# Hybrid decoder layer on 8 cores: the depthwise convolution with 64x64 diagonals in four quarters of TensorE's array

## What was changed

The diagonals shrink from 128x128 to 64x64: `diag[j][:, k, :]` now holds, for each of the 128 channels of block j, a row of 64. One tap of two blocks j = 2J and 2J + 1 is four matmuls of 64 rows x 64 columns, one in each quarter of the array: the upper or lower 64 channels (rows i) go to bank `bs[i]`, block c of the pair goes to PSUM partitions 64c to 64c + 63. So two tiles share a pair of blocks: 8, 8, 8 and 7 taps with four matmuls each. The channels in the two banks stand in another order, and the vectors of the convolution and the rows of `w_conv_out` are permuted alike. The prompt's convolution holds banks 0 and 1 now; the attention transpose moves from bank 1 to bank 2, where the attention output lies too, and stands behind the next group's norm transpose. ScalarE evacuates two banks in each odd tile, none in the even ones. Sample convolutions use the same four-quarter form.

```diff
-        diag = [rb(56 * KB + 31 * 256 * j, 31, 128) for j in range(4)]
+        diag = [rb(56 * KB + 31 * 128 * j, 31, 64) for j in range(4)]
+        ident64 = rf(72 * KB, 64)
...
-            def conv_part(G, j, b, lo, hi):
+            def conv_part(G, J, bs, lo, hi):
                 if lo == 0:
-                    pe.wait_ge(*u_ready.at(G.name, j))
-                    take(b)
...
+                    for c in range(2):
+                        pe.wait_ge(*u_ready.at(G.name, 2 * J + c))
+                        take(bs[c])
...
                 for k in range(lo, hi):
-                    if G.kind == "p":
-                        ins = pe.matmul(bank(b), lhsT=diag[j][:, k, :], rhs=UB[:, j, k:k + 512], start=(k == 0), stop=(k == 30))
...
+                    for i in range(2):
+                        for c in range(2):
+                            j, rows, cols = 2 * J + c, slice(64 * i, 64 * i + 64), slice(64 * c, 64 * c + 64)
+                            if G.kind == "p":
+                                ins = pe.matmul(bank(bs[i])[cols, :], lhsT=diag[j][rows, k, :], rhs=UB[rows, j, k:k + 512], start=(k == 0), stop=(k == 30))
...
                 def att_T(u):
                     pe.wait_ge(*pn_ready.at(G.name, u))
-                    take(1)
-                    pb = bank(1).bitcast(BF16)
+                    take(2)
+                    pb = bank(2).bitcast(BF16)
...
-                    held[1] = pT_ready.at(G.name, u)
+                    held[2] = pT_ready.at(G.name, u)
...
-                    conv_part(G, tt, 0, 0, 16)
+                    conv_part(G, tt // 2, (0, 1), 16 * (tt % 2), 16 * (tt % 2) + 8)
                     att_T(2 * tt)
...
-                    conv_part(G, tt, 0, 16, 31)
+                    conv_part(G, tt // 2, (0, 1), 16 * (tt % 2) + 8, min(16 * (tt % 2) + 16, 31))
                     att_av(2 * tt)
-                    att_T(2 * tt + 1)
                     if tt < len(nt):
                         norm_T(nt[tt])
+                    att_T(2 * tt + 1)
                     og_T(G, tt)
...
             def stage_sample(G):
...
-                for j in range(4):
-                    conv_part(G, j, 2 if j % 2 == 0 else 6, 0, 31)
+                conv_part(G, 0, (2, 6), 0, 31)
+                conv_part(G, 1, (4, 5), 0, 31)
...
                     av_evac(2 * tt)
-                    conv_out_(G, tt, 0)
+                    if tt % 2:
+                        conv_out_(G, tt - 1, 0)
                     pT_evac(2 * tt + 1)
+                    if tt % 2:
+                        conv_out_(G, tt, 1)
                     if tt < len(nt):
                         group_evac(GROUPS[G.gi + 1], tt)
                     og_evac(G, tt)
```

More of the change, by code:

```diff
@@ L546, in stage_proj @@
                     held[b] = hgt_ready.at(G.name, tt)
-            def conv_part(G, j, b, lo, hi):
+            def conv_part(G, J, bs, lo, hi):
                 if lo == 0:
-                    pe.wait_ge(*u_ready.at(G.name, j))
-                    take(b)
-                    if G.gi == 0:
-                        pe.wait_ge(*diag_ready.at(j))
-                for k in range(lo, hi):
-                    if G.kind == "p":
-                        ins = pe.matmul(bank(b), lhsT=diag[j][:, k, :], rhs=UB[:, j, k:k + 512], start=(k == 0), stop=(k == 30))
-                    else:
-                        ins = pe.matmul(bank(b)[:, 0:128].rearrange("p (s t) -> p s t", s=16), lhsT=diag[j][:, k, :], rhs=ubs[:, j, :, k:k + 8],
-                                        start=(k == 0), stop=(k == 30))
+                    for c in range(2):
+                        pe.wait_ge(*u_ready.at(G.name, 2 * J + c))
+                        take(bs[c])
+                        if G.gi == 0:
+                            pe.wait_ge(*diag_ready.at(2 * J + c))
+                for k in range(lo, hi):
+                    for i in range(2):
[3 more added lines that the diff above has]
+                                ins = pe.matmul(bank(bs[i])[cols, :], lhsT=diag[j][rows, k, :], rhs=UB[rows, j, k:k + 512], start=(k == 0), stop=(k == 30))
+                            else:
+                                ins = pe.matmul(bank(bs[i])[cols, 0:128].rearrange("p (s t) -> p s t", s=16), lhsT=diag[j][rows, k, :],
+                                                rhs=ubs[rows, j, :, k:k + 8], start=(k == 0), stop=(k == 30))
                 if hi == 31:
-                    ins.then_inc(*conv_done.up(G.name, j))
-                    held[b] = conv_evac.at(G.name, j)
+                    ins.then_inc(*conv_done.up(G.name, J))
+                    held[bs[0]] = conv_evac.at(G.name, 2 * J)
+                    held[bs[1]] = conv_evac.at(G.name, 2 * J + 1)
             def ln_sums(G):
@@ L956, in conv_out_ @@
             def conv_out_(G, j, b):
-                act.wait_ge(*conv_done.at(G.name, j))
+                act.wait_ge(*conv_done.at(G.name, j // 2))
                 act.activation(out=Fp(G, j), in_=bank(b)[:, 0:G.W], func=AF.Identity, scale=0.5, bias=vecT[:, j, 31:32])
@@ L994, in pT_evac @@
                         act.wait_ge(*mix_done.at(G.name, u - 2))
-                    act.copy(pT(u % 2), bank(1).bitcast(BF16)[:, 0:512]).then_inc(*pT_ready.up(G.name, u))
+                    act.copy(pT(u % 2), bank(2).bitcast(BF16)[:, 0:512]).then_inc(*pT_ready.up(G.name, u))
                 def av_evac(u):
@@ L1026, in stage_sample @@
                 for j in range(4):
-                    conv_out_(G, j, 2 if j % 2 == 0 else 6)
+                    conv_out_(G, j, (2, 6, 4, 5)[j])
                 def keys(q_):
@@ L1175, in vector_program @@
             dve.wait_ge(*consts_in.at("all"))
+            dve.tensor_tensor(ident64, identf[:, 0:64], identf[:, 64:128], op=ALU.add).then_inc(*setup_dve.up("id64"))
+            dve.wait_ge(*setup_dve.at("id64"))
             dve.wait_ge(*setup_act.at("vec"))
@@ L1187, in vector_program @@
             for j in range(4):
-                dve.tensor_tensor(diag[j], identf[:].unsqueeze(1).to_broadcast([128, 31, 128]),
-                                  vecT[:, j, 0:31].unsqueeze(2).to_broadcast([128, 31, 128]), op=ALU.mult).then_inc(*diag_ready.up(j))
+                dve.tensor_tensor(diag[j], ident64.unsqueeze(1).to_broadcast([128, 31, 64]),
+                                  vecT[:, j, 0:31].unsqueeze(2).to_broadcast([128, 31, 64]), op=ALU.mult).then_inc(*diag_ready.up(j))
                 if j < 3:
@@ L1224, in stage_proj @@
                 if G.kind == "p" and G.gi:
-                    dve.wait_ge(*conv_done.at(GROUPS[G.gi - 1].name, 3))
+                    dve.wait_ge(*conv_done.at(GROUPS[G.gi - 1].name, 1))
                     dve.tensor_copy(UB[:, :, 0:30], UB[:, :, 512:542]).then_inc(*own(G.name, "carry"))
@@ L1237, in stage_proj @@
                         if j == 0:
-                            dve.wait_ge(*conv_done.at("p3", 3))
+                            dve.wait_ge(*conv_done.at("p3", 1))
                         dve.scalar_tensor_tensor(ubs[:, j, :, 30:38], thp(j % 2)[:, 0:128].rearrange("p (s t) -> p s t", s=16), 1.0,
@@ L1651, in sync_program @@
                 sp.dma_start(out=o_ncs[s_, 22:30, :], in_=thp(0)[8 * s_:8 * s_ + 8, :]).then_inc(*conv_out.up("all" if s_ == 15 else s_))
-            sp.wait_ge(*conv_done.at("s", 3))
+            sp.wait_ge(*conv_done.at("s", 1))
             sp.wait_ge(*bf_done["cache"].at(7))
@@ L1826, in make_in_maps @@
     w_in, wg, wu = inp["w_in"][0], inp["w_ffn_gate"][0], inp["w_ffn_up"][0]
+    perm = np.arange(512).reshape(2, 2, 2, 64).transpose(0, 2, 1, 3).reshape(512)
     late = []
+    w_co = inp["w_conv_out"][0][perm]
     for d in range(8):
@@ L1830, in make_in_maps @@
         late += [rows(w_in[:, 3584 + 1024 * b + c:3584 + 1024 * b + c + 128]) for b in range(3)]
-        late += [rows(inp[n][0][:, c:c + 128]) for n in ("w_conv_out", "w_hg_out", "w_mem_out")]
+        late += [rows(w[:, c:c + 128]) for w in (w_co, inp["w_hg_out"][0], inp["w_mem_out"][0])]
     late.append(rows(inp["w_out"][0]))
@@ L1841, in make_in_maps @@
         "vec36": np.ascontiguousarray(np.concatenate(
-            [inp["conv_w"][0], inp["conv_b"], inp["conv_ln_g"], inp["conv_ln_b"], inp["hg_lb_logits"]], axis=0), f),
+            [inp["conv_w"][0], inp["conv_b"][:, perm], inp["conv_ln_g"][:, perm], inp["conv_ln_b"][:, perm], inp["hg_lb_logits"]], axis=0), f),
         "hgn": np.ascontiguousarray(inp["hg_norm_g"][0].reshape(1, 128), f),
```

## The program it belongs to

```python
u = ca * sigmoid(cb)                              # (B, L, 512)
u_ext = concatenate([conv_prefix, u], axis=1)     # 30 rows of prefix
c = causal_dwconv(u_ext, conv_w, conv_b)          # out[t, ch] = sum_k w[k, ch] * u_ext[t + k, ch] + b[ch]
c = silu(layernorm(c)); p_conv = c @ w_conv_out   # (512, 1024)
...
s = einsum('blhd,bmhd->bhlm', qm, mem_k) * 128 ** -0.5
om = einsum('bhlm,bmhd->blhd', softmax(s), mem_v)
```

## The kernel as it stood

| what | before |
|---|---|
| median of three runs | 1644.79 us |
| profiled execution: time / span | 1644.98 us / 1643.4 us |
| mean granted TensorE clock, 8 cores | 0.907 to 0.914 |
| busy: PE / DVE / ACT / POOL | 81% / 42% / 31% / 11% |
| chain that ended last, by engine | PE 67%, DVE 10%, DMA 8%, issue 6%, ACT 4%, POOL 3% |
| the prompt's convolution matmuls (L556) | x480 recorded, 119.1 us busy |
| the same on the chain | 4% of the span |

### Its profile

One profiled execution on the slowest core, in us unless ns is written; L12 is line 12 of the kernel. 1 busy time (PEld: TensorE's weight loads), 2 busy tenths in 40 slices (PEclk: granted clock), 3 DMA queues, 4 the chain that ended last, 5 costly groups with the idle time before them and its releaser, 6 DMA issues.

```text
span 1643.4 us, 22058 instructions; the slowest of 8 cores (1635.3 to 1643.4 us)
## 1 busy us (share of the span) xinstructions
PE 1326.1 (81%) x7531; PEld 672.4 (41%) x7648; DVE 688.7 (42%) x1019; ACT 515.4 (31%) x1097; POOL 180.1 (11%) x298
## 2 busy tenths in 40 slices
PE   2166896896897776544998989876999999999997
PEld 1032442442443445422444444453444444444446
DVE  3238558648647553512454454543112212212222
ACT  2124644644644444510233333332111111111101
POOL 1003203203203100300011110100000000000000
PEclk9578998998999888566999999986999999999999
DMA  8932593593591499794055632135912002011020
GB/s 160 182 95 26 84 144 68 83 143 71 83 143 43 68 120 237 259 312 176 1 133 124 170 89 92 51 117 183 323 52 90 13 23 107 0 71 58 1 78 33
DMA packets 43624, 176.88 MB, mean 108 GB/s; under 512 B 11819, under 2 KB 12843, under 8 KB 32365
## 3 DMA queue, kind: packets, MB, share of 16 engines
q1 hardware_dynamic: 37037, 128.80, 23.4%
q0 software_dynamic: 6480, 46.66, 22.5%
HBM read 182.86 MB, written 77.20 MB: 158 GB/s over the span
## 4 chain that ended last, share of the span: by engine, by line
PE 67%; DVE 10%; DMA 8%; issue 6%; ACT 4%; POOL 3%; SPq 1%; DVEq 0%; POOLq 0%; ACTq 0%
PE Q L445 50%; PE Q L818 10%; PE Q L556 4%; DVE arena L1268 2%; DMA arena<-x_all 2%; DMA arena<-gains 2%; DMA gA<-gains 2%; DVE arena L1300 1%; DMA br_d<-arena 1%; DMA arena<-b_kt 1%; ACT arena L969 1%; POOL stat L1537 1%; DVE arena L1277 1%; ACT arena L845 1%; DMA arena<-b_late 1%
## 5 line engine op out<-in xcount | busy, mean ns | idle before, releaser
L445 PE MATMUL Q<-arena 128*128 128x512 bf16 (+2 forms) x5010 | 938.1, 347 | 109.5 <-DVE arena L1427 42.7
L445 PEld LDWEIGHTS Q<-arena 128*128 128x128 bf16 x5096 | 464.6, 102 | 574.7 <-issue 137.0
L1466 DVE TENSOR_TENSOR arena<-arena,Q 128x512 bf16<-128x512 f32 (+1 forms) x110 | 66.8, 608 | 272.7 <-PE Q L445 271.9
L818 PE MATMUL Q<-arena 128*128 128x512 bf16 x733 | 161.3, 379 | 0.8
L1148 ACT ACTIVATE arena<-Q 128x512 f32<-128x512 f32 (+1 forms) x110 | 58.7, 533 | 289.3 <-PE Q L445 286.8
L1477 POOL TENSOR_SCALAR stat<-stat 128x1 f32<-128x1 f32 x70 | 19.5, 278 | 1035.2 <-ACT arena L845 1035.2
L1115 ACT ACTIVATE arena<-Q 128x512 f32<-128x512 f32 (+1 forms) x120 | 63.6, 533 | 210.6 <-PE Q L445 167.6
L1427 DVE SCALAR_TENSOR_TENSOR arena<-arena,Q 128x512 f32<-128x512 f32 (+1 forms) x120 | 70.9, 605 | 123.6 <-PE Q L445 80.4
L556 PE MATMUL Q<-arena 128*128 128x512 bf16 x480 | 119.1, 402 | 2.1 <-issue 1.5
L818 PEld LDWEIGHTS Q<-arena 128*128 128x128 bf16 x748 | 73.1, 98 | 88.0
L845 ACT ACTIVATE arena<-Q 128x1024 bf16<-128x1024 f32 x34 | 34.8, 1023 | 169.9 <-PE Q L818 119.2
(11 more groups left out here) (160 smaller groups left out, 1108.8 us busy)
## 6 DMA issues: line engine op xcount, KB each, us to landing
b_late<-w_late POOLq DMA_DIRECT2D x27, 1024.0 KB, 14.7
arena<-x_all SPq DMA_DIRECT2D x34, 512.0 KB, 3.9
arena<-b_late SPq DMA_DIRECT2D x10, 1024.0 KB, 19.3
arena<-b_late SPq DMA_DIRECT2D x8, 1152.0 KB, 14.4
x_d<-arena SPq DMA_DIRECT2D x17, 512.0 KB, 2.8
arena<-x_d SPq DMA_DIRECT2D x17, 512.0 KB, 3.6
y<-arena SPq DMA_DIRECT2D x17, 512.0 KB, 2.6
arena<-b_late SPq DMA_DIRECT2D x13, 512.0 KB, 19.9
```

The costliest lines, as they stand in the source:

```text
L445: ins = pe.matmul(out, lhsT=a, rhs=b, start=(start and i == 0), stop=(stop and i == n - 1))
L818: ins = pe.matmul(bank(b), lhsT=act3(j)[:, 128 * tt:128 * tt + 128], rhs=wfd[:, j, 512 * hf:512 * hf + 512], start=(j == 0), stop=(j == 21))
L1466: dve.tensor_tensor(act3(j)[:, 0:G.W], sg3(j % 2)[:, 0:G.W], bank(2 * (j % 2) + 1)[:, 0:G.W], op=ALU.mult).then_inc(*act_ready.up(G.name, j))
```

## A guess before measuring

The prediction took the tile chain, with one half convolution per tile on TensorE, as the bound. Gains of 18, 4 and 1 us sum to 23, less 7 for the clock: 16 us net, 1629 us, range 1613 to 1655.

## Timing with the edit

Change in run time: +0.59%.

The kernel after takes 1655.01 us (median of four, 1653.16 to 1655.61 apart from one disturbed run), the kernel before 1644.97 us in the same comparison: a ratio of 1.0059, interval 1.0042 to 1.0077. It is slower by about 10 us, where 16 us less had been forecast. The profiled execution took 1654.41 us; its cores span 1637.0 to 1652.9 us (before: 1635.3 to 1643.4), with a mean granted clock of 0.887 to 0.894 (before: 0.907 to 0.914).

The account below looks back on a forecast made before the run.

Parts of the forecast that it names:

- Four quarters at once: Prompt's tile stages: four quarter matmuls run together, so each half convolution falls from 3.40 to about 1.7 us.
- The fear that column quarters or weight loads would run one after another: Convolution taps: 1.3 times the time for two halves, 1 us more per half, 1662 us; chance of slower 0.18.
- The gain of the chain, 22 us: Four tile stages: 2.3 us per pair of tiles, 18 us for eight pairs, plus 4 us for the stages' first tiles.
- The clock: Tile stages: TensorE less busy, so a lower granted clock (0.97 toward 0.84) takes back 7 us.
- The paired evacuations: ScalarE's queue in odd tiles: two evacuations of 2 x 0.69 us; odd tile gains near nothing, next tile about 1.7 us.
- The shared bank: Attention's moved transpose in tile stages: it already waited 0.91 us and shifts with its softmax; no cost counted.
- The sample group's convolution: Sample group, 83 ns a tap: twice the matmuls, each small, counted as 1 us gained.

## Looking back

### Why the prediction was wrong

**The main cause.** The prediction had 23 us gained by a convolution of half the length, 7 us lost to a lower clock, and next to nothing lost to the new order: 16 us faster. Both parts were measured alone. With the order of before and half the taps left out, the kernel took 1648.66 us against 1646.94 us (ratio 1.0014, 1.0001 to 1.0028): the halved convolution is worth nothing here, where 15 us had been forecast for the prompt's (22 less 7), and that is the larger part of the 26 us between forecast and result. The new order is the rest: with half the taps in both, it took 1657.56 us against 1648.66 us in the old order. With the new order and full matmuls for all taps it took 1665.1 us against 1646.14 us, a loss of 19 us. The change itself is at 1655.01 us. So, in ratios: new order +1.2%, shorter convolution -0.55% within that order, and quarters in place of half the taps no difference that can be measured.

Where the time went, on the median of eight cores (us; a stretch between two tile stages holds the LayerNorm sums of the one group and the projections of the next; each figure is a median by itself, so a column adds up to within 0.5 us):

| | before | half the taps, old order | after |
|---|---|---|---|
| first tile stage starts at | 165.9 | 166.0 | 163.7 |
| four tile stages, sum | 208.1 | 198.8 | 208.1 |
| three stretches between, sum | 220.5 | 225.1 | 225.1 |
| LayerNorm sums in these, sum | 23.0 | 27.3 | 27.5 |
| last tile stage ends at | 594.4 | 589.4 | 596.9 |

**Four quarters at once: right.** The prediction took half a convolution from 3.40 to about 1.7 us. At full clock 32 quarter matmuls take 1.92 us by the timeline, 8 full ones 1.89 us. The Trainium skill, "TensorEngine Tiling (Array Packing)", section "The Solution", calls 64x64 four independent tiles; the trace agrees, by these two times. The fear that column quarters or weight loads would run one after another was unfounded.

**The gain of the chain, 22 us: mis-sized.** The prediction gave a pair of tiles 2.3 us and the first tile of a stage about 1 us more. With the old order and half the taps the four tile stages together became 9.3 us shorter (208.1 to 198.8 us), and a pair of tiles gained about 0.5 us (11.96 and 12.22 us against twice 12.36). Softmax did end the first half, as the prediction said: 0.7 us of the 0.9 us forecast were gained at the transpose behind it. But the rest of the tile ran slower on TensorE. In the kernel after, the 1.7 us put down for the tile behind an odd one did not come: in group p1 the two took 12.84 and 12.72 us, longer than before.

**The clock: right in kind, too small in size; the step that failed first.** The prediction took 7 us back for it. The granted clock over 165 to 595 us went from 0.92 to 0.86 or 0.87, on all eight cores; with 0.5 and 1.0 the only levels in the records, that is 1.2 GHz for 16% of the stretch before and 26 to 28% after, some 45 us more. It fell as much with half the taps in full matmuls (0.85 to 0.88, either order), so it is the missing work that loses it, not the form of the matmuls; with all taps in the new order it was 0.89 or 0.90. A half convolution of the kernel after that met 1.2 GHz took 3.6 us, as long as the one that it replaced at 2.4 GHz (16 matmuls, 3.62 us). The prediction looked at the tiles alone, but the low clock was met behind them too: the LayerNorm sums after the first three tile stages took 4.3 us more with half the taps and 4.5 us more after, and that is nearly all of the 4.6 us by which the stretches between grew. The Trainium skill, "TensorE: Matmul & The Clock Gate", Part 1, says that the throttled state is the default and that activity releases it; the trace agrees, for the first half convolution of each tile stage, behind a stretch with TensorE busy for half of the time (11.5 of 24 us ahead of group p2's), took 3.63 us and the second of the same tile 1.92 or 1.93 us.

**What was gained did not arrive.** With half the taps in the old order the tile stages ended 5.0 us earlier, and of that 1.8 us were left when the sample group's wait for the gains began (729.3 against 731.1 us). Between the two the DMA share is 0.96 to 0.99, and the chain holds one long transfer of the sample group (`br_d<-arena`), 15.9 to 18.2 us before and 15.2 to 28.1 us with half the taps (medians 17.4 and 19.0 us).

**The paired evacuations: the other step that failed.** The prediction had seen that the odd tile's second evacuation stands ahead of the banks that the next tile needs, and booked it as a gain forgone, "near nothing" for the odd tile, with 1.7 us for the tile behind. With the convolution at full length it made the odd tile 1.0 us longer (13.32 against 12.36 us), and the tile behind it in the same group 1.4 us longer: behind TensorE's wait of 0.75 us the clock was down (0.88 over that tile, half convolution 4.93 us in place of 3.62). Over all stages the pairing cost 15 us: tiles ended at 613.0 us against 597.9 us in the kernel before with attention's transposes moved to bank 2 alone. With the short convolution it cost less: 1657.56 us in the new order against 1648.66 us in the old, 9 us with the moved transposes in it. Pairing also makes a pair of tiles wait for two blocks of input and hold two banks; no run takes that apart from ScalarE's queue, whose wait is the one that the timelines show.

**The shared bank: nearly right.** The prediction gave it nothing. With attention's transposes in bank 2 and behind the norm transpose, and nothing else changed, the kernel took 1650.29 us against 1646.94 us, 0.2%.

**The sample group's convolution: right in the matmuls, wrong in the sum.** The prediction counted 1 us gained. On the slowest core TensorE was busy with the 248 quarter matmuls for 6.6 us; the 124 full ones had taken 10.3 us. But TensorE stood still for 4.09 us before the 202nd of them, so the stretch took 10.7 us. The stop is there on all eight cores (2.5 to 4.8 us), and in no kernel with full matmuls. That a kernel of more instructions could lose time this way was in no term of the prediction.

**What it adds up to.** After, the first tile stage starts 2.2 us earlier (not explained), the tile stages are as long as before, and the stretches between them 4.6 us longer, so the last one ends 2.5 us later (596.9 against 594.4). The wait for the gains begins 5.4 us later, and the slowest core sets the time: the cores span 16 us after (1637.0 to 1652.9) where they spanned 8. They are apart already where the sample convolution starts, at 636.5 to 645.3 us after and 636.2 to 640.5 us before. Why is not settled. TensorE's stops in the convolution, 3.9 to 9.9 us a core, are one candidate: the two cores with the least of them (3.9 and 5.6 us) reached the wait for the gains first.

**What stays open.** Whether the quarters would gain if the clock were held, the evacuations stood in separate tiles and TensorE did not stop. Issuing the second half convolution twice brought the clock back to about 0.90 and the time to 1658.84 us only, but with 9.2 us of idle time in TensorE's prompt convolution, 9.1 of them unexplained.

### What to carry to other kernels

Where TensorE's work fills the time beside a chain of softmax, norm and evacuation on other engines, making it shorter lengthens TensorE's waits and can lower its granted clock, so that the short work takes as long as the long one; look at the granted clock of the stretch, and try the time with half of the work left out before building the clever form. Look at what a new layout does to the evacuating engine's queue: one evacuation of 1.3 us put ahead of those that the next tile's banks wait for cost more here than the shared bank. Four quarters of the array do give about four times the matmuls in the same time, but that is four times the instructions for the same time: look for stops of TensorE that no wait explains. And before a rate is read off a stretch, look whether the engine stood still in it.

### What was not expected of the hardware

- TensorE stood still within rows of independent quarter matmuls with no wait in the profile: 3.23 us after 26 of 32 in the kernel after, 4.09 us after 201 of 248 in its sample group, 3.62 us with the matmuls doubled. In one kernel the stops come before the same matmuls on several or all cores (after: the 679th and 729th quarter matmul of the prompt, and the 202nd of the sample group). No kernel with full matmuls has a stop of over 0.4 us in its convolution. On the slowest cores the time without a known wait before the prompt's convolution matmuls was 0.5 us with 496 matmuls, 5.9 us with 992, 9.1 us with 1472 and 11.5 us with 1984, and the instruction queue's packets grew from 65 to 70, 73 and 77. Loading of code is the likely reason; it was not isolated. The timeline of the kernel after:

```profile
449.88 1.70 PE L564 MATMUL Q<-arena 64*64 64x512 bf16 x26
454.81 1.06 PE L564 MATMUL Q<-arena 64*64 64x512 bf16 x6 [3.23 <-issue]
```

- In the new order with all taps in full matmuls, one tile with a wait of 0.75 us more was enough for TensorE to be at 1.2 GHz at the start of the next, where the kernel before held 2.4 GHz in these tiles.
- At 128 columns, too, four quarter matmuls take about the time of one full one: at 1.2 GHz 80 of them came in 2.00 us (after, from 645.2 us), 25 ns each, and 21 full ones in 2.00 us (before, from 640.0 us), 95 ns each.
